# Expert stage of a hybrid encoder block: three token blocks of output products between the two activations, two behind them

## Chip, core and metric

One core of a Trainium2 chip runs the whole kernel. The metric is the time on the device in microseconds (us), the median of three runs. TensorE, VectorE, ScalarE, GpSimd and SyncE run side by side and wait for each other through semaphores.

## What is computed

The layer is a retention and mLSTM mixer, then a product-key expert layer, then a norm. The change lies in the expert layer, whose reference reads, cut to its core:

```python
q = (xt @ wq).reshape(t, PEER_HEADS, 2, PEER_DKEY // 2)
sub = einsum('thpd,hpnd->thpn', q, keys)         # scores against 128 keys, twice
...                                               # top 16 of each, top 16 of their sums
expert = i1 * PEER_NKEYS + i2                     # 16 of 16384 experts per head, 8 heads
gates = softmax(best)
u = take(down, ei)                                # rows of 1024
act = gelu(einsum('td,ted->te', xi, u))
out = einsum('te,ted->td', gi * act, take(up, ei))
```

There are 1024 tokens of width 1024, 16384 experts, and everything is float32.

## The kernel before

The mixer, the router and a stage that writes a table of gates come first. The expert stage follows, and it alone is changed. It treats the 8 blocks of 128 tokens in two ways at once.

Five blocks (640 tokens) are **dense**: for every expert the activation of every token is computed, multiplied by a gate that is mostly zero, and multiplied with the expert's up row. The 16384 experts go by in 64 **windows** of two chunks (j = 0, 1) of 128 experts. Each float32 operand is split into a high and a low part, and three products replace one.

Three blocks are **gathered**: GpSimd fetches the rows that a token needs with indirect DMAs, one row per partition, into a ring of eight buffers (L1376). VectorE takes a dot product with each down row (L1575) and adds each up row, weighted, to `xg` (L1582). For each head of each block that is 16 down rows, then 16 up rows. These 768 row operations are laid over windows 1 to 60, 64 of them to five windows (13, 13, 13, 13, 12, by `FIRST`, L1266). I call the five windows of such a round W1 to W5. W1 holds dot products only; W2 three of them and then ten weighted rows; W3 six weighted rows and seven dot products; W4 nine dot products and four weighted rows; W5 twelve weighted rows. Window 31 is a W1, window 35 a W5.

**TensorE in a window w** (`window` in the tensor block):
1. `turn_down(w, 1)`: eight transposes of chunk 1's down rows into `tr` (L1401).
2. `activations(w, 0)`: 48 products of 320 columns into `pj` (L1411).
3. `outputs(w, ..., EARLY)`: for each of the blocks of tokens in `EARLY`, 12 products of 512 columns (L1430) that belong to the window before, into one of two output buffers `OB[0]`, `OB[1]`.
4. `turn_down(w + 1, 0)`, `activations(w, 1)`, and `outputs` for the blocks in `LATE`.

A buffer of `OB` is two of the eight banks. The blocks use the two in turn, five to a window, so that block n + 2 may begin only when VectorE has read block n:

```python
adds.wait(pe, v * DENSE + (tb - 1 - DENSE))
...
last = mm(OB[(par + tb) % 2][:, d], a[turn][j][:, tok], u[turn][j][:, d], ...)
```

**VectorE in a window**, in this order: the low part of chunk 1's transposed down rows (`dt_lo`, L1587); 3 rows; the low part of up chunk 0 (`up_lo`, L1597); 2 rows; `by_gate` of chunk 0 (`pr`, L1593), which needs the GELU; `add_out` (L1611, adds an output block from `OB` to `xo`) for the blocks in `EARLY`, with one row behind the first; the low part of the gated scores (`s_lo`, L1602); `dt_lo` of the next window's chunk 0; 2 rows; `up_lo`; 3 rows; `by_gate` of chunk 1; `add_out` for the blocks in `LATE`, with up to one row behind each and `s_lo` between the first of them and the next. Rows that are not there are left out; with 13 in the list the last of `LATE` finds none before the change.

**ScalarE in a window**: the high part `dt_hi` (L1462), the high parts of up chunks 0 and 1 (L1471), in W2 the GELU of 16 dot products (L1503), the GELU of chunk 0 (L1467), the high scores (L1475), `dt_hi`, in W4 the GELU of 16 dot products, the GELU of chunk 1, the high scores.

**SyncE** fetches for j = 0, 1 in turn: down rows (when their transposes are done), gates (when `by_gate` has read the last ones), up rows (L1335, L1339, L1344). The queue is in order, so up rows stand behind the gates.

When a gathered block is complete, its norm is put into the first window of the next block's rows (`finish`, L1672, just behind `by_gate` of chunk 1, ahead of the adds of `LATE`); this happens twice in windows of rounds and once after them.

Of the kernel before, what the change touches and what calls it, by code (L numbers as in the profile page):

```python
# [1249 lines left out]
def expert_stage(nc, io, ident, x1_dram, xn_dram, g_dram, xt_hi, xt_lo, expert, gate, blocks, out, kept):  # L1250
# [13 lines left out]
    WINDOWS = io["peer_down"].shape[0] // P // 2  # L1264
    HALF = 5
    FIRST = (0, 13, 26, 39, 52, 64)  # L1266
    EARLY, LATE = (0, 1), (2, 3, 4)
    BODIES = blocks * NH // 4
    ALONE = WINDOWS - BODIES * 2 * HALF
    assert NH % 4 == 0 and ALONE >= 0 and ALONE % 2 == 0 and TD // 2 <= 512  # L1270
# [436 lines left out]
def build(nc, io, out):  # L1707
# [9 lines left out]
    with ExitStack() as ctx:  # L1717
        ident = ctx.enter_context(nc.sbuf_tensor("ident", [P, P], F32))
        front = ctx.enter_context(ExitStack())
        weights = front.enter_context(nc.sbuf_tensor("weights", [P, D // P, io["w_in"].shape[1]], F32, side="right"))  # L1720
        out_banks = [front.enter_context(nc.psum_tensor(f"out{i}", [P, 512], F32)) for i in range(2)]
        ahead = {n: front.enter_context(nc.sbuf_tensor("ahead_" + n, shape, F32, side="right"))
                 for n, shape in (("yT", [P, D // P, P]), ("y1", [P, D // P, P]), ("xin", [P, D]), ("g2", [P, D]),
                                  ("iota", [P, TOPK]))}
        mix_stage(nc, io, y_dram, weights, ident, out_banks, ahead)
        xt_hi = ctx.enter_context(nc.sbuf_tensor("xt_hi", [P, D // P, dense], F32R))
        xt_lo = ctx.enter_context(nc.sbuf_tensor("xt_lo", [P, D // P, dense], F32R))

        expert = ctx.enter_context(nc.sbuf_tensor("expert", [P, gathered * N + 2 * TOPK], U32))
        gate = ctx.enter_context(nc.sbuf_tensor("gate", [P, gathered * N], F32))  # L1730
        with ExitStack() as inner:
            pair_t = inner.enter_context(nc.sbuf_tensor("pair_t", [P, 3, dense], F32))
            router_stage(nc, io, weights, ident, y_dram, x1_dram, xn_dram, gathered, xt_hi, xt_lo, expert, gate,
                         pair_t, out_banks, ahead)
            front.close()
            kept = nc.alloc_semaphore("gates_kept")
            pair_stage(nc, io, g_dram, pair_t, NB - gathered, kept)
        expert_stage(nc, io, ident, x1_dram, xn_dram, g_dram, xt_hi, xt_lo, expert, gate, gathered, out, kept)
# [51 lines left out]
```

## Time and profile before

| | |
|---|---|
| median of 3 runs | 3207.62 us (3204.42 to 3210.51) |
| profiled execution, its own time | 3207.2 us |
| its span | 3205.5 us |
| TensorE busy | 2991.8 us, 93% |
| VectorE busy | 2639.0 us, 82% |
| ScalarE busy | 902.7 us, 28% |
| GpSimd busy | 988.5 us, 31% |
| DMA queue of the gathers | 36.9% of 16 engines' span |
| DMA queue of the plain transfers | 22.9% |
| chain that ended last | TensorE 60%, VectorE 5%, DMA 2% |

The span runs from the first to the last instruction; the execution's own time is 1.7 us more. Busy time of TensorE counts matmuls that overlap by their pipeline, so a busy share near one does not prove that none was late. The chain of waits is followed back from the last instruction, at each step to what released it. Where it changes from TensorE to VectorE, TensorE waited.

### The profile page before, as it was taken

The page shows a single profiled execution, that of the slowest core. Times are in us where ns is not written, and L with a number is a line of the kernel's source. Part 1 is how long each engine was busy: PE and PEld are TensorE (multiplying, and loading weights), DVE is VectorE, ACT ScalarE, POOL GpSimd, SP SyncE. Part 2 cuts the span into 40 slices and gives each one's busy share as a digit, 9 for nine tenths or more (in the row PEclk, how much of TensorE's full clock was granted, in tenths as well). Part 3 has the DMA queues.
Part 4 walks back from the last instruction along what each step waited for, and adds up shares of the span by engine and source line. Part 5 has one row for each costly group of instructions (what it writes and reads, how often), then busy time and mean ns, then how long its engine had stood idle before and what let it go on. Part 6 is the DMA issues. An engine that isn't in the chain of part 4 may idle for free.

```text
span 3205.5 us, 49215 instructions
## 1 busy us (share of the span) xinstructions
PE 2991.8 (93%) x18047; PEld 2610.9 (81%) x18047; DVE 2639.0 (82%) x4941; ACT 902.7 (28%) x1364; POOL 988.5 (31%) x824
## 2 busy tenths in 40 slices
PE   8999999899992786799999999999999999999998
PEld 6766776687882785699999999999999999999997
DVE  3565565278789885699999999999999999999974
ACT  3223331222222774222222222222222222222222
POOL 0000000000000000455455555555555555555510
PEclk9999999999996888899999999999999999999999
DMA  6000015111100467898899889898989999898951
GB/s 228 20 20 25 23 49 177 53 47 33 53 14 1 117 197 236 311 328 315 314 328 322 318 327 339 315 327 312 330 316 328 333 322 325 310 329 317 323 187 67
DMA packets 282902, 692.07 MB, mean 216 GB/s; under 512 B 26664, under 2 KB 111916, under 8 KB 282800
## 3 DMA queue, kind: packets, MB, share of 16 engines
q0 software_dynamic: 112896, 411.09, 36.9%
q1 hardware_dynamic: 151488, 264.21, 22.9%
q10 hardware_dynamic: 18416, 15.73, 1.5%
q8 instruction: 25, 0.41, 0.1%
q14 instruction: 77, 0.63, 0.1%
HBM read 632.23 MB, written 58.72 MB: 216 GB/s over the span
## 4 chain that ended last, share of the span: by engine, by line
PE 60%; DVE 5%; DMA 2%; issue 1%; DVEq 0%; ACT 0%; SPq 0%; ACTq 0%
PE pj L1411 28%; PE ob L1430 27%; PE tr L1401 3%; PE gb L1197 2%; DVE second L1178 2%; DVE first L1174 1%; DMA gate_scratch<-whole 1%; DMA raw<-in_peer_down 1%; DVE xg L1582 0%; DVE fine L1156 0%; DVE xo L1611 0%; DVE coarse L1160 0%; DVE xo L1703 0%; DVE dt_lo L1587 0%; DVE s_lo L1602 0%
## 5 line engine op out<-in xcount | busy, mean ns | idle before, releaser
L1376 POOL DMA_INDIRECT ring<-in_peer_down,rows x384 | 474.5, 1236 | 843.5 <-issue 449.6
L1376 POOL DMA_INDIRECT ring<-in_peer_up,rows x384 | 480.4, 1251 | 348.0 <-DVE xg L1582 160.6
L1582 DVE SCALAR_TENSOR_TENSOR xg<-ring,weight,xg 128x1024 f32<-128x1024 f32 x384 | 493.4, 1285 | 20.9 <-DVE xg L1582 0.9
L1430 PE MATMUL ob<-up_hi,s_hi 128*128 128x512 f32 x1280 | 499.8, 390 | 0.8 <-DVE xo L1611 0.7
L1430 PE MATMUL ob<-up_lo,s_hi 128*128 128x512 f32 x1280 | 499.2, 390 | 0.0
L1430 PE MATMUL ob<-up_hi,s_lo 128*128 128x512 f32 x1280 | 498.1, 389 | 0.0
L1411 PE MATMUL pj<-xt_hi,dt_hi 128*128 128x320 f32 x2048 | 477.9, 314 | 0.0
L1411 PE MATMUL pj<-xt_lo,dt_hi 128*128 128x320 f32 x2048 | 466.8, 309 | 0.0
L1411 PE MATMUL pj<-xt_hi,dt_lo 128*128 128x320 f32 x2048 | 466.7, 309 | 0.0
L1575 DVE SCALAR_TENSOR_TENSOR ring<-ring,xng 128x1024 f32<-128x1024 f32 x384 | 454.5, 1219 | 0.0
L1611 DVE TENSOR_TENSOR xo<-ob,xo 128x1024 f32<-128x1024 f32 x320 | 389.1, 1219 | 31.4 <-PE ob L1430 30.9
L1411 PEld LDWEIGHTS pj<-xt_lo,dt_hi 128*128 128x128 f32 x2048 | 342.8, 188 | 0.0
L1411 PEld LDWEIGHTS pj<-xt_hi,dt_lo 128*128 128x128 f32 x2048 | 342.6, 188 | 0.0
L1411 PEld LDWEIGHTS pj<-xt_hi,dt_hi 128*128 128x128 f32 x2048 | 339.1, 188 | 0.2 <-issue 0.2
L1430 PEld LDWEIGHTS ob<-up_hi,s_hi 128*128 128x128 f32 x1280 | 240.3, 188 | 51.4 <-DVE xo L1611 6.8
L1430 PEld LDWEIGHTS ob<-up_lo,s_hi 128*128 128x128 f32 x1280 | 240.3, 188 | 50.1
L1430 PEld LDWEIGHTS ob<-up_hi,s_lo 128*128 128x128 f32 x1280 | 240.3, 188 | 44.5
L1462 ACT CAST dt_hi<-tr 128x1024 fp32r<-128x1024 f32 x129 | 131.2, 1017 | 485.6 <-PE tr L1401 465.6
L903 PEld LDWEIGHTS pb<-ahead_y,weights 128*128 128x128 f32 x2048 | 230.0, 192 | 5.7 <-issue 2.9
L903 PE MATMUL pb<-ahead_y,weights 128*128 128x128 f32 x2048 | 230.7, 275 | 2.3 <-ACT ahead_y L831 2.3
L550 PE MATMUL out<-weights,hT 128*128 128x512 f32 x512 | 225.4, 594 | 0.0
L1467 ACT ACTIVATE pr<-pj 128x640 f32<-128x640 f32 x128 | 90.5, 707 | 441.7 <-PE pj L1411 441.7
(264 smaller groups left out, 3878.2 us busy)
## 6 DMA issues: line engine op xcount, KB each, us to landing
raw<-in_peer_down SPq DMA_DIRECT2D x129, 512.0 KB, 9.3
upr<-in_peer_up SPq DMA_DIRECT2D x128, 512.0 KB, 7.6
gw<-gate_scratch SPq DMA_DIRECT2D x128, 320.0 KB, 5.9
gate_scratch<-whole SPq DMA_DIRECT2D x4, 8192.0 KB, 28.0
weights<-in_w_in SPq DMA_DIRECT2D x7, 2048.0 KB, 14.8
weights<-in_peer_wq SPq DMA_DIRECT2D x4, 2048.0 KB, 8.0
gate_scratch<-whole ACTq DMA_DIRECT2D x1, 8192.0 KB, 34.9
ring<-in_peer_down,rows POOLq DMA_INDIRECT x384, 7.1
```

The costliest lines, as they stand in the source:

```text
L550: last = mm(bk[:, :], hT[:, k, :], w_in[:, k, col:col + W], start=(k == 0), stop=(k == KC - 1))
L903: last = mm(hv(banks[2 + j // 4])[:, j % 4, :], wq[:, k, j * P:(j + 1) * P], x2T[:, k, :], start=(k == 0), stop=(k == KC - 1))
L1178: V.tensor_tensor(second[i][:, :, :], iota[:, :].unsqueeze(1).broadcast_to([P, BY_DVE, P]), pair_t[:, 1, at].unsqueeze(2).broadcast_to([P, ...
L1376: nc.gpsimd.indirect_dma_start(buf[:, :], None, table, bass.IndirectOffsetOnAxis(ap=index, axis=0)).then_inc(arrived, 16)
L1401: last = tp(TR[:, k, :], raw[j][:, k * P:(k + 1) * P], ident[:, :])
L1411: last = mm(PB[:, i, 0:TD // 2], a[j][:, k, :], x[:, k, i * TD // 2:(i + 1) * TD // 2], start=(k == 0 and n == 0), stop=(k == KC - 1 and n ...
L1430: last = mm(OB[(par + tb) % 2][:, d], a[turn][j][:, tok], u[turn][j][:, d], start=(n == 0), stop=(n == 5))
L1462: A.copy(dt_hi[j][:, :, :], TR[:, :, :]).then_inc(hi_done[j], 1)
L1467: A.activation(halves(pr[j]), PB[:, :, 0:TD // 2], ACT.Gelu).then_inc(gelu_d[j].sem, 1)
L1575: V.scalar_tensor_tensor(slot, slot, 1.0, xng[:, :], ALU.mult, ALU.mult, accum_out=act_in[:, k:k + 1]).then_inc(read.sem, 1)
L1582: V.scalar_tensor_tensor(xg[:, :], slot, weight[:, k:k + 1], xg[:, :], ALU.mult, ALU.add).then_inc(read.sem, 1)
L1611: V.tensor_tensor(xo[:, tb, :], OB[(par + tb) % 2][:, :], xo[:, tb, :], ALU.add).then_inc(adds.sem, 1)
```

## The change

One line is changed. The third block of tokens moves from `LATE` to `EARLY`:

```diff
     FIRST = (0, 13, 26, 39, 52, 64)
-    EARLY, LATE = (0, 1), (2, 3, 4)
+    EARLY, LATE = (0, 1, 2), (3, 4)
     BODIES = blocks * NH // 4
```

On TensorE the 12 products of block 2 now run ahead of `turn_down(w + 1, 0)` and `activations(w, 1)` instead of behind them. On VectorE the add of block 2 moves in front of `s_lo` of chunk 0. Behind `by_gate` of chunk 1 stand the adds of blocks 3 and 4: add 3, a row, `s_lo` of chunk 1, add 4, a row. The thirteenth row of a window, which stood behind add 3 of the same window, now stands behind add 4. No instruction is added or removed.

## Rows read from the trace of the kernel before

**Rows 1.** The page's head: the profiled execution.
```profile
span 3205.5 us, 49215 instructions
```

**Rows 2.** Busy time by stretch: windows 1 to 60; clock, DMA share, GB/s last.
```profile
1315.10:3087.60 1772.50, 1771.65 (x10322) 1618.99 (x10320) 1724.12 (x1985) 430.13 (x520) 947.38 (x760) 1.00 0.90 321
```

**Rows 3.** Waits of TensorE's weight loads in that stretch: total us, times, longest.
```profile
PEld ob L1430 <- DVE xo L1611: 6.8, 16, 0.8
```

**Rows 4.** Chain of waits, windows 30 to 34: start, us, what.
```profile
2197.67 1.23 DVE xo L1611
...
2201.97 0.87 PE tr L1401 x8
...
2231.42 0.87 PE tr L1401 x8
2232.30 7.04 PE pj L1411 x48
...
2252.71 8.17 PE ob L1430 x36
2260.88 0.87 PE tr L1401 x8
...
2319.78 0.87 PE tr L1401 x8
```

**Rows 5.** VectorE's timeline, window 32 (a W2) to the next window's first add.
```profile
2246.90 1.22 DVE L1587 TENSOR_TENSOR dt_lo<-tr,dt_hi 128x1024 fp32r<-128x1024 f32 x1
...
2256.50 1.22 DVE L1611 TENSOR_TENSOR xo<-ob,xo 128x1024 f32<-128x1024 f32 x1
2257.63 1.28 DVE L1582 SCALAR_TENSOR_TENSOR xg<-ring,weight,xg 128x1024 f32<-128x1024 f32 x1
2258.82 0.82 DVE L1602 TENSOR_TENSOR s_lo<-pr,s_hi 128x640 fp32r<-128x640 f32 x1
...
2264.15 4.05 DVE L1582 SCALAR_TENSOR_TENSOR xg<-ring,weight,xg 128x1024 f32<-128x1024 f32 x3
2268.12 1.22 DVE L1597 TENSOR_TENSOR up_lo<-upr,up_hi 128x1024 fp32r<-128x1024 f32 x1
...
2272.61 1.22 DVE L1611 TENSOR_TENSOR xo<-ob,xo 128x1024 f32<-128x1024 f32 x1
```

**Rows 6.** VectorE's timeline, window 31 (a W1) to the next one's first add.
```profile
2217.30 1.22 DVE L1587 TENSOR_TENSOR dt_lo<-tr,dt_hi 128x1024 fp32r<-128x1024 f32 x1
...
2231.32 0.09 DVE L1575 DVE_READ_ACCUMULATOR ring<-ring,xng 128x1 f32 x1
...
2233.38 1.23 DVE L1587 TENSOR_TENSOR dt_lo<-tr,dt_hi 128x1024 fp32r<-128x1024 f32 x1 [0.70 <-ACT dt_hi L1462]
...
2242.70 1.22 DVE L1611 TENSOR_TENSOR xo<-ob,xo 128x1024 f32<-128x1024 f32 x1
```

**Rows 7.** VectorE's timeline, window 33 (a W3) to the next one's first add.
```profile
2277.01 1.22 DVE L1587 TENSOR_TENSOR dt_lo<-tr,dt_hi 128x1024 fp32r<-128x1024 f32 x1
...
2301.08 1.22 DVE L1611 TENSOR_TENSOR xo<-ob,xo 128x1024 f32<-128x1024 f32 x1
```

**Rows 8.** VectorE's timeline, window 34 (a W4) to the next one's first add.
```profile
2305.66 1.23 DVE L1587 TENSOR_TENSOR dt_lo<-tr,dt_hi 128x1024 fp32r<-128x1024 f32 x1
...
2331.47 1.22 DVE L1611 TENSOR_TENSOR xo<-ob,xo 128x1024 f32<-128x1024 f32 x1
```

**Rows 9.** VectorE's timeline, window 41: the norm of a finished block.
```profile
2521.34 1.27 DVE L1672 SCALAR_TENSOR_TENSOR done<-xg,ss,fg 128x1024 f32<-128x1024 f32 x1
2522.53 1.21 DVE L1611 TENSOR_TENSOR xo<-ob,xo 128x1024 f32<-128x1024 f32 x1
```

**Rows 10.** ScalarE's waits from 1600 us on: total us, times, longest.
```profile
ACT up_hi L1471 <- DMA upr<-in_peer_up: 64.5, 38, 3.8
```

**Rows 11.** ScalarE's timeline, window 31: the first high part, the GELU.
```profile
2203.79 1.05 ACT L1471 CAST up_hi<-upr 128x1024 fp32r<-128x1024 f32 x1
...
2209.93 0.71 ACT L1467 ACTIVATE pr<-pj 128x640 f32<-128x640 f32 x1 [1.35 <-PE pj L1411]
```

## The prediction

> **What bounds the kernel now.** I read the page first, for where TensorE is busy, then the stretch of windows 1 to 60, then the chain of waits through five windows, then VectorE's timeline for the same windows, and last ScalarE's waits for transfers. The page's span is 3205.5 us [rows 1], the execution's own time 3207.2, the median of the runs 3207.62; I sum against 3207.2 and the median lies 0.4 above.
>
> Windows 1 to 60 take 1772.5 us at clock 1.00 [rows 2]; the two ends are the starts of `turn_down(1, 1)` and `turn_down(61, 1)`. The chain through windows 32 to 34 is TensorE alone: from transposes to transposes 2260.88 - 2231.42 = 29.46 us, and three windows in 2319.78 - 2231.42 = 88.36, so 29.45 each [rows 4]. Sixty of these are 1767.2. Only about 5.3 us of the stage are waits of TensorE, and they are for VectorE's adds (6.8 us by the waits' count [rows 3]). The chain shows the mechanism: in window 30 it goes from an add of block 2 to 12 products of block 4 to the next transposes [rows 4], because block 4 uses block 2's buffer. So TensorE is the bound, and VectorE stands just behind it. Its timeline from window 32 on has no hole [rows 5].
>
> **What the change removes, adds and moves.** Work is neither added nor removed. TensorE's order costs nothing by itself: one window stays 29.45. What changes is which block can be late. Before, the dangerous one was block 4 in `LATE`; block 4 is now alone with block 3 and its buffer was read half a window earlier. That wait goes, worth at most 5.3 us. Now block 2 in `EARLY` must wait for add 0, which stands right behind `by_gate` of chunk 0. Everything depends on when VectorE gets to add 0.
>
> *When TensorE wants it.* I count from the start of a window's transposes in the chain. `EARLY` with three blocks ends at 0.87 + 7.04 + 8.17 = 16.08 [rows 4]. From the start of an add that held TensorE up to the next transposes it is 2201.97 - 2197.67 = 4.30 [rows 4]. Add 0 must therefore start by 16.08 - 4.30 = 11.78. In window 32 before, it starts at 2242.70 - 2231.42 = 11.28 [rows 6, 4]; with the old order it would just be in time.
>
> *When VectorE comes.* Add 2 now waits for block 2, so it starts at about 16.1 whatever VectorE did before. That is the new fixed point. Before, VectorE was held up at add 1, 2.7 earlier (8.17 / 3), and again ahead of `dt_lo`: 0.70 in window 32 [rows 6]. Now `dt_lo` of the next chunk 0 comes 1.96 after its transposes (2233.38 - 2231.42, where it waits for ScalarE [rows 6, 4]; the chain add 2, `s_lo` takes as long). From there to the next window's add 0 VectorE does what it did before between the same two places, less one add (add 2 has moved ahead of it). The row that moved from behind add 3 to behind add 4 stays inside. An add costs 2257.63 - 2256.50 = 1.13 [rows 5]. The loop from transposes to transposes (those of chunk 0, behind `EARLY`) over VectorE is then 1.96 + that stretch + 4.30:
>
> - W2 to W3: 2272.61 - 2246.90 = 25.71 [rows 5], less 1.13 is 24.58; the loop is 30.84. TensorE needs 29.45, so it stands 1.39.
> - W4 to W5: 2331.47 - 2305.66 = 25.81 [rows 8], less 1.13 is 24.68; the loop is 30.94, TensorE stands 1.49.
> - W1 to W2: 2242.70 - 2217.30 = 25.40 [rows 6], but this holds idle time. From the dot's last instruction at 2231.32, where add 4 could have started, to `dt_lo` at 2233.38 are 2.06, of which the add is 1.13; 0.93 is idle and goes, since the row behind add 4 fills that place. 25.40 - 0.93 - 1.13 = 23.34, loop 29.60, TensorE stands 0.15.
> - W3 to W4: 2301.08 - 2277.01 = 24.07 [rows 7], less 1.13, loop at most 29.20: nothing. W5 to W1: W5 has 12 rows, none behind add 4; against W3 to W4 it has three linked weighted rows (below, 0.2 each) and a few tenths of small work more and a row of 1.14 less, and stays under 29.45.
>
> So the stalls lie in W2 (0.15), W3 (1.39) and W5 (1.49): 3.03 a round, 36.4 for twelve rounds. The two windows with a finished block's norm have 2522.53 - 2521.34 = 1.19 more on VectorE [rows 9], in a W1 whose loop is already 0.15 over: 2.4 in all. Window 1 starts its rows late and may give a few tenths. Together 39 of new waiting, less 5.3 of the old: **+33.5 us, 3207.2 + 33.5 = 3240.7**, and 3241 for the median.
>
> The prices behind weighted rows matter, since they alone separate W2 and W4 from W1. A weighted row alone takes 2258.82 - 2257.63 = 1.19; three in a run take 2268.12 - 2264.15 = 3.97, which is 1.19 + 2 x 1.39 [rows 5]: each one that waits for the row before it, through a semaphore, costs 0.2 more. The Trainium skill (VectorE: DVE Perf Modes, The DRAIN you can't avoid) says of copies in a run that a semaphore behind each costs nothing over one at the end. This trace disagrees for these rows, 1.39 against 1.19. By that rule a run of six linked rows would be 1.2 shorter, and it makes the rival below.
>
> *What I cost at nothing.* The tail (the last five blocks in one go) and windows 61 to 63 have no rows; add 0 waits there for TensorE. `s_lo` of chunk 1 comes later by some 2.7 but is needed only behind the next window's first activations, 7.9 into it. On SyncE's queue the gates of chunk 1 wait for `by_gate` of chunk 1, which moves back by 2.7 (8.17 / 3) and less where it was late; the up rows of chunk 1 stand behind them in the queue, and so do the next down rows, which have half a window to spare. The up rows do not: ScalarE waits for them already, in total 64.5 us, longest 3.8 [rows 10], ahead of the GELU. In window 31 the first high part starts 1.82 after the transposes' start and the GELU at 7.96 [rows 11, 4]. The longest wait puts the second high part at about 1.82 + 1.05 + 3.8 = 6.7. With 2.7 more it is 9.4, its GELU at 10.5, `by_gate` at 11.3 at the earliest. `by_gate` will come at about 12.4 in W3 and W5 (their add 0 is at 11.78 + 1.39 or 1.49, less the 0.8 of an operation of 640 columns [rows 5]) and at about 10.6 in a W1. So cover remains in the windows that count; the worst landings in a W1 would be late by under a microsecond. If the cover were gone by 1 us in all 24 bad windows, it costs 24.
>
> **The rivals.**
>
> *Nothing takes the place of the old wait (faster).* The move pulls block 4 away from block 2, and its wait of 5.3 us ends: 3207.2 - 5.3 = 3202. For it speaks that add 0 in window 32 comes 0.5 before it is needed. It decides if the W2 and W4 stretches are 1.4 to 1.5 shorter than I read; against it, the rows of VectorE there have no idle time that could shrink. 4%. That the change leaves the time alone is nearly the same, with waits as large as before: 3%.
>
> *The weighted rows run without their link (small loss).* W2 to W3 has six linked rows in the stretch (groups of 2, 3, 3, 2), W4 to W5 four; at 0.2 each the stalls are 0.2 and 0.7. With 0.15 and the norms: 12 x 1.05 + 2.4 - 5.3 = +9.7, 3217. Against it: 1.39 is measured. 3%.
>
> *Up rows land too late (larger loss).* The transfers come later by 2.7 and the DMA engines are busy 0.90 of the time [rows 2]. If ScalarE's wait pushes the GELU past VectorE's arrival by 1 us in two windows of five, 3240.7 + 24 = 3265. It decides from a lateness of 1.1 us beyond the shift in W3 and W5. The gathers' landings belong here too: the rows come in a denser run behind `by_gate` of chunk 1. 11%.
>
> *The clock falls.* TensorE stands 0.15 to 1.5 us some 36 times. With a wait at block 4 in it, the stretch has clock 1.00 [rows 2]. If one standing in each round took a window to the 1.2 GHz level, a window's 29.45 would double: 12 x 29.45 = 353 more, 3594. The Trainium skill (TensorE: Matmul & The Clock Gate, A second HAM failure mode: psum-queue depth-cycling) tells of a kernel whose clock went up and down because TensorE paused briefly between groups of matmuls. The present waits, up to 0.8 [rows 3], did not do that. 1%.
>
> **How the numbers follow.** Forecast 78%, faster 4%, same 3%, small loss 3%, late transfers 11%, clock 1%. A measurement of this kernel can tell about 0.2% (6.4 us) from no change; 3217 and up are slower, 3202 is faster by 0.17% and I split its 4% in halves. So faster 0.03, same 0.05, slower 0.92. The likeliest case's own range: each of the three loops is good to about 0.15, 3 x 12 x 0.15 = 5.4, and late rows may add as much again: 3234 to 3251. For 8 in 10 I take in part of the small loss and of the late transfers: 3226 to 3256.
>
> **What would show it.** The waits of TensorE for `xo` should rise from 6.8 to about 39 us, in some 36 windows, all ahead of the third block of `EARLY` and none ahead of block 4. The rounds should take 29.45, 29.6, 30.84, 29.45, 30.94. VectorE should stand at add 2 in every window, and no longer ahead of chunk 1's `dt_lo`. ScalarE's wait for up rows should grow by 1 to 2.7 a window without its GELU reaching `by_gate`. The clock stays 1.00. I am wrong if the loop is closed elsewhere (GELU or gather late), or if add 2 is not VectorE's fixed point.

## The result and the profile after

The changed kernel takes 3240.72 us (median of four runs, 3239.6 to 3244.42) against 3208.68 before: a ratio of 1.0104, 95% interval 1.0086 to 1.0121. The forecast was 3241, slower. That the two agree to a few tenths is partly luck: the forecast summed from 3207.2, not 3208.7, and foresaw 33.5 us more, where 32.0 were measured.

The head of the page after, and windows 1 to 60 by stretch (its ends are again the transposes that open windows 1 and 61; columns as in [rows 2]):

```profile
span 3237.9 us, 49215 instructions
```

```profile
1313.00:3120.10 1807.10, 1776.74 (x10323) 1617.06 (x10321) 1724.37 (x1983) 427.37 (x520) 945.83 (x760) 1.00 0.88 314
```

Against [rows 2] the stage is 1807.1 - 1772.5 = 34.6 us longer, 1.1 more than forecast; it also begins 2.1 earlier, which the change does not explain, and the span grows by 32.4. The clock is 1.00 in both. The counts of instructions in the head are equal and the change adds no work, so I read all of it as waiting. The waits in that stretch, of TensorE's weight loads, its matmuls, VectorE, ScalarE:

```profile
ACT up_hi L1471 <- DMA upr<-in_peer_up: 213.3, 60, 6.5
...
DVE xo L1611 <- PE ob L1430: 55.7, 60, 1.3
PEld ob L1430 <- DVE xo L1611: 44.7, 37, 2.0
...
PE ob L1430 <- DVE xo L1611: 30.3, 26, 1.5
```

TensorE waits for an add 37 times, 44.7 us, where it was 16 times and 6.8 [rows 3]. VectorE now waits for TensorE ahead of an add exactly 60 times: once a window, at add 2. TensorE's timeline shows one of the waits, in window 33, a W3:

```profile
2289.46 0.39 PE L1430 MATMUL ob<-up_lo,s_hi 128*128 128x512 f32 x1
2290.96 0.50 PE L1430 MATMUL ob<-up_hi,s_hi 128*128 128x512 f32 x1 [1.11 <-DVE xo L1611]
2291.29 0.39 PE L1430 MATMUL ob<-up_hi,s_lo 128*128 128x512 f32 x1
...
2293.82 1.03 PE L1401 MATMUL tr<-ident,raw 128*128 128x128 f32 x8
```

From one product to the next are 1.50 us where 0.23 is the usual step. The row says 1.11 because a product's own time overlaps the next; TensorE stands 1.50 - 0.23 = 1.27, and the next step, 0.33, is a tenth too long. Twelve products after the pause come the transposes, so this is the third block of `EARLY`. VectorE's timeline for the same place, to be read against [rows 5]:

```profile
2265.09 1.23 DVE L1587 TENSOR_TENSOR dt_lo<-tr,dt_hi 128x1024 fp32r<-128x1024 f32 x1
...
2274.70 1.22 DVE L1611 TENSOR_TENSOR xo<-ob,xo 128x1024 f32<-128x1024 f32 x1
...
2277.76 1.22 DVE L1611 TENSOR_TENSOR xo<-ob,xo 128x1024 f32<-128x1024 f32 x1
2278.89 1.27 DVE L1582 SCALAR_TENSOR_TENSOR xg<-ring,weight,xg 128x1024 f32<-128x1024 f32 x1
2280.09 1.21 DVE L1587 TENSOR_TENSOR dt_lo<-tr,dt_hi 128x1024 fp32r<-128x1024 f32 x1
...
2289.68 1.22 DVE L1611 TENSOR_TENSOR xo<-ob,xo 128x1024 f32<-128x1024 f32 x1
...
2292.21 1.22 DVE L1611 TENSOR_TENSOR xo<-ob,xo 128x1024 f32<-128x1024 f32 x1
2294.01 1.22 DVE L1611 TENSOR_TENSOR xo<-ob,xo 128x1024 f32<-128x1024 f32 x1 [0.58 <-PE ob L1430]
...
2295.94 1.22 DVE L1587 TENSOR_TENSOR dt_lo<-tr,dt_hi 128x1024 fp32r<-128x1024 f32 x1
```

From `dt_lo` of chunk 0 over add 3, add 4, the moved row and `dt_lo` of chunk 1 to add 0 there is no hole: 2289.68 - 2265.09 = 24.59 us, forecast 24.58. Add 0 lets block 2 start; 4.14 later come the transposes (matmul rows begin 0.16 ahead of the chain's pieces, so this is the 4.30 of [rows 4]). Add 2 waits 0.58 for block 2, and the next `dt_lo` follows at 2295.94: a loop of 30.85.

### The profile page after: what moved, and what is told of

Its sections match the earlier page's. It is cut to its first block and busy times, and to the rows that moved or that the text cites. A ratio compares the mean times of both kernels' runs of the same rounds, so it can differ in the third digit from the quotient of the medians.

```text
span 3237.9 us, 49215 instructions
## 1 busy us (share of the span) xinstructions
PE 2995.1 (92%) x18047; PEld 2608.1 (81%) x18047; DVE 2640.4 (82%) x4941; ACT 899.7 (28%) x1364; POOL 987.9 (31%) x824
## 5 line engine op out<-in xcount | busy, mean ns | idle before, releaser
L1430 PEld LDWEIGHTS ob<-up_hi,s_hi 128*128 128x128 f32 x1280 | 240.2, 188 | 88.7 <-DVE xo L1611 44.7
L1587 DVE TENSOR_TENSOR dt_lo<-tr,dt_hi 128x1024 fp32r<-128x1024 f32 x129 | 157.3, 1219 | 48.9 <-ACT dt_hi L1462 48.8
```

What stands on the lines that cost most here:

```text
L1587: V.tensor_tensor(dt_lo[j][:, :, :], TR[:, :, :], dt_hi[j][:, :, :].bitcast(F32), ALU.subtract).then_inc(lo_done[j].sem, 1)
```

## The experiments

All ratios stand against the kernel before, measured beside each run (3206.3 to 3207.3). The window lengths below are medians over the twelve rounds, from transposes to transposes in the trace.

| kernel | W1 | W2 | W3 | W4 | W5 | windows 1 to 60 | median us |
|---|---|---|---|---|---|---|---|
| before | 29.45 | 29.45 | 29.45 | 29.45 | 29.77 | 1772.5 | 3208.7 |
| changed | 29.44 | 29.69 | 30.85 | 29.44 | 30.93 | 1807.1 | 3240.7 |
| row behind add 1 | 29.44 | 29.44 | 29.66 | 29.44 | 29.62 | 1775.6 | 3209.5 |
| the row alone moved | 29.44 | 29.76 | 29.47 | 29.44 | 30.07 | 1778.8 | 3215.0 |
| up rows first | 29.44 | 29.59 | 30.85 | 29.44 | 30.93 | 1806.6 | 3240.8 |
| no link between weighted rows | 29.44 | 29.49 | 29.69 | 29.44 | 30.15 | 1781.1 | 3217.4 |
| 14 rows in W3, 12 in W4 | 29.44 | 29.61 | 30.85 | 29.47 | 29.63 | 1791.3 | 3227.6 |
| one early | 29.84 | 31.29 | 30.87 | 30.80 | 31.79 | 1860.5 | 3295.1 |
| four early | 30.70 | 31.19 | 33.93 | 30.60 | 34.09 | 1933.4 | 3374.0 |
| four early, no link | 30.08 | 31.02 | 31.29 | 30.61 | 33.34 | 1879.0 | 3317.5 |
| one operation more | 30.20 | 30.86 | 32.11 | 30.31 | 33.80 | 1900.1 | 3335.3 |
| old order, row later | 29.45 | 29.45 | 29.45 | 29.45 | 29.45 | 1767.5 | 3204.3, 3200.8 |

**1. The new order with a shorter stretch on VectorE.**

```diff
 for tb in EARLY:
     add_out(w, tb, turn)
-    some(1 if tb == 0 else 0)
+    some(1 if tb < 2 else 0)
```

> The changed order on TensorE stays (blocks 0, 1, 2 early), but the thirteenth row of each window stands behind add 1 instead of behind add 4, where VectorE otherwise idles ahead of add 2. Loop theory (A): the stretch from the moved transposes to the next add 0 loses one row, 1.14 or 1.19 us. The loops become 28.5 (into W2), 29.65 (W3), 29.75 (W5), so TensorE stands 0.2 and 0.3 a round instead of 0.15 + 1.39 + 1.49: about 6 us of waits in all, time 3209, the same as before the change. Rival B (the up rows land late and hold the GELU): the SyncE queue is as late as in the changed kernel, so the time stays near 3240. Rival C (the order of the products on TensorE costs by itself): 3240 too.

Measured 3209.53, ratio 1.0009 (1.0000 to 1.0018). TensorE has the changed order, and the loss is gone. So neither that order nor the late up rows cost anything: in this run ScalarE waits for up rows as in the changed kernel,

```profile
ACT up_hi L1471 <- DMA upr<-in_peer_up: 202.8, 51, 6.8
```

from 1600 us on. In the changed order, one row in VectorE's idle time instead of behind add 4 takes 31 of the 32 us away.

**2. The row alone.**

```diff
 for tb in LATE:
     add_out(w, tb, turn)
-    some(1)
+    some(0 if tb == 3 else 1)
```

(applied to the kernel before.)

> The old order on TensorE and of the adds (two early, three late); only the thirteenth row moves, from behind add 3 to behind add 4. Theory A: block 4 still waits for add 2; the row delays the next window's first operations by 0.2 to 0.3, which adds some 0.2 to the wait in a W5: 3208 + 2.5 = 3211. Rival D (the row's new place by itself costs the 32 us): 3240.

Measured 3215.01, 1.0025 (1.0014 to 1.0036). The place of the row costs some 8 us here, more than the 2.5 expected: in a W2, too, add 2 comes just late (29.76), and a W5 stands 0.6 where it stood 0.3 before. It is far from 32. So the loss needs both: block 2 early, and the row in the stretch ahead of add 0.

**3. The up rows ahead of the gates on SyncE's queue.**

```diff
 fetch_down(w, j, w * 2 + j)
+fetch_up(w, j, w * 2 + j)
 fetch_gates(w, j, w * 2 + j)
-fetch_up(w, j, w * 2 + j)
```

> The changed kernel, but SyncE issues the up rows of a chunk ahead of its gates, so they no longer stand behind by_gate of chunk 1. ScalarE's waits for up rows should fall from 178 us (from 1600 us on) to under 20. Theory A: the GELU had cover anyway, 3240.7 within 1.5. Rival B: the late up rows are a good part of the 32 us, 3225 or less.

Measured 3240.83, 1.0107 (1.0091 to 1.0122). ScalarE's waits for up rows vanish altogether from the list, 178.1 us in the changed kernel from 1600 us on, and the time does not move. So the rival of the late up rows falls. That of late gathers falls too: in windows 1 to 60 of the changed kernel no wait of VectorE for a gathered row is recorded.

**4. The price of the link.** `add_row` writes into `slot` instead of `xg`, and its wait for the row before it goes:

```diff
-if k > 0:
-    read.wait(dve, g * (2 * TOPK) + (TOPK + k))
-V.scalar_tensor_tensor(xg[:, :], slot, weight[:, k:k + 1], xg[:, :], ALU.mult, ALU.add)...
+V.scalar_tensor_tensor(slot, slot, weight[:, k:k + 1], xg[:, :], ALU.mult, ALU.add)...
```

> The changed kernel, but each weighted row is written back into its own ring buffer instead of into xg, and waits for no row before it: the sum over the weighted rows is left out. Everything else is the same. Theory A with linked rows at 0.2 each: the stretch into W3 loses six links, into W5 four, into W2 one. TensorE stands 0.2 and 0.7 a round: 3216. If the link were free, as many waits as in the changed kernel: 3241.

Measured 3217.41, 1.0032 (1.0021 to 1.0044). W3 falls from 30.85 to 29.69 (-1.16 for six links) and W5 from 30.93 to 30.15 (-0.78 for four): 0.19 to 0.20 a link. Three weighted rows in a run, then `by_gate`:

```profile
2256.82 3.71 DVE L1580 SCALAR_TENSOR_TENSOR ring<-ring,weight,xg 128x1024 f32<-128x1024 f32 x3
2260.45 0.85 DVE L1591 TENSOR_TENSOR pr<-pr,gw 128x640 f32<-128x640 f32 x1
```

They take 3.63 us, against 3.97 in [rows 5]. The edit removes two things at once, the wait and the reading of what the row before wrote; experiment 9 has a pair with the wait alone.

**5. Rows shared out differently.**

```diff
-FIRST = (0, 13, 26, 39, 52, 64)
+FIRST = (0, 13, 26, 40, 52, 64)
...
-    some(1 if tb == 0 else 0)
+    some(1 if tb == 0 or (tb == 1 and len(rows) > 7) else 0)
```

> The changed kernel with 13, 13, 14, 12, 12 rows in the five windows: W3 takes one more (behind add 1), W4 has none behind add 4. Theory A: only the loop into W5 changes, a weighted row of 1.19 less and one link and a few hundredths more, so 1.49 becomes about 0.55 and all else stays: 12 x 0.94 = 11 us less, 3230. Rivals B and C: 3241.

Measured 3227.55, 1.0065 (1.0048 to 1.0082). Only W5 changes clearly, as expected, and by 1.30, not 0.94, so the time is 2.5 us below the expected 3230. Some 0.3 of the difference is seen in the trace: the weighing of the rows, which in the changed kernel waits 0.28 for ScalarE, now comes later than its GELU and the wait goes too.

**6. The move the other way.**

```diff
-EARLY, LATE = (0, 1, 2), (3, 4)
+EARLY, LATE = (0,), (1, 2, 3, 4)
```

> The move the other way: block 0 early, blocks 1 to 4 late. Theory A, by the same accounting: block 4 needs add 2 and block 3 add 1 while by_gate of chunk 1 stands 2.3 after the GELU could be read; add 2 starts at 25.7, 27.2, 26.8, 26.7, 27.6 in W1 to W5 where it is needed by 25.1, so TensorE stands 8 a round, 3300. If TensorE's wait only depended on what stands ahead of add 0, this kernel would be as fast as the one before or faster, 3203 to 3208.

Measured 3295.07, 1.0275 (1.0254 to 1.0296). TensorE stands 7.4 us a round, where 8 were expected. Here blocks 3 and 4 wait for adds 1 and 2. A group of n blocks needs n - 2 adds inside it, and they stand behind `by_gate`.

**7. The dose.**

```diff
-EARLY, LATE = (0, 1, 2), (3, 4)
+EARLY, LATE = (0, 1, 2, 3), (4,)
```

with one more row slot behind `s_lo` of chunk 1.

> The dose: blocks 0 to 3 early, block 4 alone late, adds to match, rows behind add 4 and behind the s_lo that follows. Theory A: VectorE's stretch loses one more add (1.13) and the loop gains one block (2.72), since the early products end 7.02 after a late add 0. Loops: 31.19, 32.43, 30.66, 32.53, 30.64, TensorE stands 10.2 a round, 122 in all, and 2.4 for the norms: 3327. Rivals B and C (the queue, the order by itself) give no such sum: another 2.7 of lateness for the up rows, 3250 to 3270.

Measured 3373.96, 1.0521 (1.0500 to 1.0542): 47 us above the loop's 3327. W1, W2 and W4 are as computed (30.64, 31.19, 30.66 against 30.70, 31.19, 30.60). W3 and W5 are 1.5 and 1.6 over theirs, and windows 1 to 60 take 1933.4, 41 more than the loop's 1767 + 122 + 2.4; the rest of the 47 lies outside them or is not traced. TensorE's timeline in a W3 shows why:

```profile
2357.05 0.39 PE L1430 MATMUL ob<-up_lo,s_hi 128*128 128x512 f32 x1
2360.14 0.80 PE L1430 MATMUL ob<-up_hi,s_hi 128*128 128x512 f32 x1 [2.70 <-DVE xo L1611]
2360.73 0.63 PE L1430 MATMUL ob<-up_hi,s_lo 128*128 128x512 f32 x1
2361.16 0.63 PE L1430 MATMUL ob<-up_lo,s_hi 128*128 128x512 f32 x1
...
2363.62 0.40 PE L1430 MATMUL ob<-up_lo,s_hi 128*128 128x512 f32 x1
2363.85 0.39 PE L1430 MATMUL ob<-up_hi,s_hi 128*128 128x512 f32 x1
```

Behind a pause of 2.9 us the products step by 0.43 us instead of 0.227, for some 3 us. By stretch, this W3, the W4 behind it, and window 20, one of only two windows in which such a pause was not followed by slow products:

```profile
2343.90:2377.90 34.00, 31.30 (x173) 28.08 (x172) 30.03 (x34) 6.69 (x8) 17.19 (x13) 0.95 0.76 279
2377.90:2408.50 30.60, 29.70 (x173) 26.92 (x172) 27.77 (x38) 6.96 (x9) 18.21 (x14) 1.00 0.87 312
...
1922.30:1954.80 32.50, 29.72 (x173) 26.90 (x172) 29.57 (x27) 6.69 (x8) 16.41 (x13) 1.00 0.84 312
```

The granted clock is 0.95 in the first and 1.00 in the others: a tenth of the W3 ran at 1.2 GHz instead of 2.4. Window 20 is a W5 at clock 1.00 and 32.54 us long, where the loop gives 32.53; the other, window 3, is a W3 of 32.45, where it gives 32.43. So the loop holds here too, and the excess is the clock's.

**8. Is it the pause?** Four early again, weighted rows as in experiment 4.

> Four blocks early, one late, as in the run before, but the weighted rows go into their own ring buffers and wait for none before them (their sum is left out). In the run with four early TensorE stood 2.9 us in W3 and W5, behind which its products ran at a pitch of 0.43 instead of 0.227 us for some time, at a mean clock of 0.95 in those windows; that is 1.6 a window, 24 windows. Without the links the standing becomes about 1.8 in W3 and 2.2 in W5. If the clock falls only behind the longest pauses, all windows keep clock 1.00 and the time is 3300 to 3312. If the 1.6 us belong to four blocks in a row whatever the pause, the windows stay slow and the time is 3340 or more.

Measured 3317.52, 1.0343 (1.0324 to 1.0362). W3 now pauses 1.7 us and is 31.29, at clock 1.00: four blocks in a row do not bring the clock down by themselves. But in ten windows of the rounds the clock still fell, behind 10 of the 14 pauses of 2.1 us and more (mostly W5); at 1.6 us each these are 16 us, and 3317.5 less 16 lies in the 3300 to 3312 expected for an undisturbed clock. The time lies between the two expectations. So pauses well short of 2.9 us can do it.

**9. One operation more on VectorE.** The changed kernel with

```diff
+V.tensor_tensor(up_lo[turn][1][:, :], upr[1][:, :], up_hi[turn][1][:, :].bitcast(F32),
+                ALU.subtract).then_inc(e["twice"], 1)
+dve.wait_ge(e["twice"], w + 1)
 low_part(w, turn, 1)
```

> The changed kernel with the low part of up chunk 1 computed twice, the second waiting for the first: 1.34 us more of VectorE in the stretch between add 2 and the next add 0, no other work. Loop theory: every loop grows by 1.34, so TensorE stands 1.5, 2.7, 1.0, 2.8 and 0.95 in W2, W3, W4, W5, W1, 9.0 a round: 3207.2 - 5.3 + 108 + 2.4 = 3312 at an undisturbed clock. Behind pauses of 2.7 and 2.8 us the clock should fall for some microseconds as it did behind 2.9 with four blocks early and, in nine windows, behind 2.2 to 2.6 without the links: 24 windows at 1.6 make it 3350. If VectorE's stretch were not what TensorE waits for, the operation would hide and the time stay 3241.

Measured 3335.25, 1.0398 (1.0368 to 1.0428). An operation that nobody needs, on an engine busy 82% of the span, costs 95 us: with it VectorE's stretch is on the path in all five windows, W1 and W4 too. The expected 1.34 for the operation was too much. In VectorE's timeline,

```profile
2319.83 1.22 DVE L1636 TENSOR_TENSOR up_lo<-upr,up_hi 128x1024 fp32r<-128x1024 f32 x1
2321.09 1.22 DVE L1597 TENSOR_TENSOR up_lo<-upr,up_hi 128x1024 fp32r<-128x1024 f32 x1
2322.23 4.05 DVE L1582 SCALAR_TENSOR_TENSOR xg<-ring,weight,xg 128x1024 f32<-128x1024 f32 x3
```

the second of the pair, which waits for the first but does not read its result, starts 1.26 behind it; the row behind, which waits for neither, 1.14. The W2, W3 and W5 in which the clock stayed up grew by 1.2 to 1.3. Pauses of 2.5 to 2.6 us brought the clock down in some windows and not in others. Windows 33 and 38 are both a W3 with a pause of 2.5 us:

```profile
2327.30:2361.00 33.70, 31.37 (x173) 28.09 (x172) 31.14 (x35) 7.27 (x9) 14.46 (x14) 0.95 0.81 291
...
2486.30:2518.30 32.00, 29.68 (x173) 26.90 (x172) 31.03 (x35) 7.20 (x9) 14.45 (x14) 1.00 0.87 306
```

From transposes to transposes they are 33.65 and 32.06 us long, 1.6 apart. The clock fell in 17 windows, not 24, so the time lies between 3312 and 3350.

**10. A version without any wait.** The kernel before, its old order, with one row less ahead of `by_gate` of chunk 1 and one behind add 4:

```diff
 low_part(w, turn, 1)
-some(3)
+some(2)
```

> The kernel before, with one row of the three ahead of by_gate of chunk 1 moved to behind add 4. Theory A: add 2 in a W5 starts 1.2 to 1.4 earlier, at 24.5 after the transposes, where it is needed by 25.2, and TensorE never waits for xo in the rounds: 5 us less than before, 3203. If the waits for xo are not the 5 us above sixty windows of 29.45: 3208.

> The version without any wait for xo in the rounds once more, to narrow its interval against the kernel before: 0.999 again.

Measured 3204.33, 0.9989 (0.9980 to 0.9998), and 3200.84, 0.9981 (0.9972 to 0.9990). TensorE waits for no add in the stage:

```profile
1318.20:3085.70 1767.50, 1767.49 (x10322) 1620.24 (x10321) 1723.57 (x1984) 428.08 (x520) 925.25 (x760) 1.00 0.90 322
```

1767.5 us are sixty windows of 29.45. This is faster than both kernels by a little, and the floor of this stage as long as TensorE's own work stays. What helps is the place that the row left, ahead of add 2, for which block 4 waits in the old order. The place behind add 4 is no gain by itself: a row put there from behind add 3 cost the old order 8 us (experiment 2).

## Why the prediction was right

- *TensorE bound, 5.3 us of waits for adds before.* Shown by experiment 10: without them the stage is 1767.5 and not 1772.5.
- *The new wait is block 2 for add 0, from VectorE's stretch behind add 2.* Shown by the 60 waits at add 2, by the third block's late start, and by experiments 1 and 9, which shorten and lengthen the stretch and move the time by -31 and +95 us.
- *The sizes.* Forecast lengths 29.45, 29.6, 30.84, 29.45, 30.94; measured 29.44, 29.69, 30.85, 29.44, 30.93. The stretch of [rows 5] less one add is exact to 0.01; the least exact is W2, which stands 0.24 us where 0.15 were forecast. The norms' windows lie in W2, 30.79 in window 22, 1.34 more than 29.45 where 0.15 + 1.19 were added up. The stage has 39.9 us of waiting over sixty windows of 29.45 against 39 forecast. The medians agree better still (3240.72 against 3241), and that is luck: the changed kernel enters the stage 2.1 us earlier, for no reason that the prediction gives.
- *The old wait goes.* Yes: in the changed kernel the longer steps between products all lie at the third block.
- *The link at 0.2 us*, on which W3 and W5 hang: experiment 4. A weighted row that waits for the one before it and reads its result cost 0.19 to 0.20 us more here each time. The Trainium skill (VectorE: DVE Perf Modes, The DRAIN you can't avoid) says of copies in a run that a semaphore behind each costs nothing; these rows disagree. In experiment 9 the wait without the reading cost 0.12 (1.26 against 1.14), for another operation; how the 0.2 divides between wait and reading is not shown.
- *The late up rows have cover.* Yes in the sum (experiment 3). In a W1 the cover was nearly used up, as the text said. In window 31 of the changed kernel ScalarE's timeline reads

```profile
2225.32 1.06 ACT L1471 CAST up_hi<-upr 128x1024 fp32r<-128x1024 f32 x1 [5.18 <-DMA upr<-in_peer_up]
2226.27 0.70 ACT L1467 ACTIVATE pr<-pj 128x640 f32<-128x640 f32 x1
```

  so the GELU starts at 9.2 after the matmul row that opens the window (2217.1), where it was 8.1; `by_gate` follows at 10.8, still VectorE's own time. In window 21, where ScalarE also has a finished block to square, the GELU ends only 0.10 ahead of `by_gate`, and the window is still 29.44 us long.
- *What was less exact.* The wait by the weight loads' count is 44.7 and not 39, probably because a weight load can be held while products still run; the windows' lengths are the better measure. The wait for up rows grew from 79.3 to 213.3 us over windows 1 to 60, 2.2 a window, within the 1 to 2.7 that was given; the longest is 6.5.
- *The rival of the clock was mis-sized, not its mechanism.* The forecast took one whole window at 1.2 GHz (29.45 us) for a fall. Experiments 7 to 9 show the real price: some 3 us of products at half pace, 1.6 us a fall. In the changed kernel the clock never fell in windows 1 to 60; its pauses end at 1.7 us. The Trainium skill (TensorE: Matmul & The Clock Gate, A second HAM failure mode: psum-queue depth-cycling) tells of a clock that goes down and up again because of pauses between groups of matmuls; with pauses of 2 us and more these runs agree.

## What to carry to other kernels

Where one engine waits for another to empty one of two buffers, count from the last place at which the second engine is certain to idle: its work from there to the read that frees the buffer, plus the consumer's path behind it, is the loop, and whichever is longer, loop or own work, sets the pace. Moving work between two groups moves that place; a row of 1.2 us a window cost 31 us more behind add 4 of the new order than behind its add 1, and in the old order 8 more behind add 4 than behind add 3. VectorE's busy share of 82% is an average over the whole span and did not tell of this. In the stage alone it is 97% (1724.12 of 1772.50 us, [rows 2]), and its timeline shows no hole.

## What the runs showed of the hardware

- How TensorE's granted clock answered to a single pause between its products (the step less the usual 0.227 us), in the kernels of experiments 6 to 9 and the changed one: it never fell behind a pause of up to 1.9 us; behind 2.0 us it fell at two of three; with four blocks early and no link behind 10 of 14 pauses of 2.1 us and more; with one operation more behind 17 of 26 of 2.5 us and more; with four blocks early behind 24 of 26 of 2.8 us and more. The same pause did it in one window and not in the next. Each fall made products of 512 columns step 0.43 instead of 0.227 us for about 3 us. A loss through waiting is thus no longer linear in the wait: the kernel with four blocks early lost some 41 us of its 166 that way (windows 1 to 60 take 1933.4, and the loop without a fall gives 1767 + 122 + 2.4 = 1892).
- Weighted rows of 1024 columns on VectorE, each waiting for the last and reading what it wrote, started 1.39 us apart; without both, a row took 1.2. Two subtractions of 1024 columns started 1.26 us apart where the second waited for the first without reading its result; without a wait the next operation came after 1.14.
